# Hybrid two-layer model on one core: one pool of nine weight slots for the experts; norm, projection and logits by token half

**Trace summary.** How to read it: one execution, slowest core, us unless ns; L and a number is a source line. 1 busy time by engine, 2 the same in 40 slices (tenths; PEclk the granted TensorE clock), 3 DMA queues, 4 the chain that set the end, 5 groups by cost and what they waited for, 6 DMA issues and landing times.

```text
span 885.6 us, 11117 instructions
## 1 busy us (share of the span) xinstructions
PE 802.8 (91%) x4464; PEld 466.3 (53%) x4464; DVE 273.4 (31%) x779; ACT 172.0 (19%) x408; POOL 56.2 (6%) x49
## 2 busy tenths in 40 slices
PE   6999999899999999996569999999899999998662
PEld 5887478746444443443238768555644344434331
DVE  2465955615321111211114134332621111111104
ACT  2443131402110100110012125541210011101002
POOL 1020120201100000000004000000200000000001
PEclk9999999999999999998889999999999999999777
DMA  9954223376497999999999620118999699999991
GB/s 311 385 197 175 96 96 126 136 289 249 149 387 280 335 364 395 392 396 392 393 396 361 238 95 24 73 48 321 403 342 379 249 356 390 395 395 392 397 390 52
DMA packets 108990, 248.85 MB, mean 281 GB/s; under 512 B 4936, under 2 KB 7568, under 8 KB 108944
## 3 DMA queue, kind: packets, MB, share of 16 engines
q1 hardware_dynamic: 103808, 241.18, 73.6%
q0 software_dynamic: 1456, 5.26, 1.7%
q10 hardware_dynamic: 3680, 1.77, 0.8%
HBM read 247.13 MB, written 1.06 MB: 280 GB/s over the span
## 4 chain that ended last, share of the span: by engine, by line
PE 72%; DMA 10%; DVE 7%; SPq 6%; issue 2%; ACT 1%; POOL 1%; ACTq 0%; POOLq 0%; PEldq 0%; DVEq 0%
PE bank L889 17%; PE bank L574 16%; DMA ring<-in_moe_w_up 8%; PE bank L921 7%; SPq L463 6%; PE bank L871 5%; PE bank L931 4%; PE bank L1161 3%; PE bank L825 3%; DMA ring<-in_moe_w_down 2%; PE bank L1149 2%; PE bank L583 2%; PE bank L947 1%; PE bank L548 1%; PE bank L554 1%
## 5 line engine op out<-in xcount | busy, mean ns | idle before, releaser
L1207 ACT ACTIVATE arena<-bank 128x512 f32<-128x512 f32 (+6 forms) x154 | 71.7, 471 | 528.1 <-PE bank L889 164.1
L889 PE MATMUL bank<-ring,arena 128*64 128x512 f32 x704 | 155.1, 594 | 2.3 <-DMA ring<-in_moe_w_up 2.3
L574 PE MATMUL bank<-xT,ring 128*128 128x256 f32 x640 | 142.7, 381 | 0.4 <-ACT xT L1207 0.3
L574 PEld LDWEIGHTS bank<-xT,ring 128*128 128x128 f32 x640 | 120.2, 190 | 18.2 <-issue 2.4
L889 PEld LDWEIGHTS bank<-ring,arena 128*64 128x64 f32 x704 | 50.3, 137 | 99.7 <-issue 98.2
L947 PE MATMUL bank<-ring,arena 128*32 128x256 f32 x512 | 43.3, 512 | 36.5 <-DMA ring<-in_moe_w_up 32.1
L921 PE MATMUL bank<-ring,arena 128*64 128x512 f32 x320 | 72.7, 596 | 0.0
L1944 DVE COPY arena<-bank 64x512 f32<-64x512 f32 x24 | 16.7, 694 | 134.3 <-PE bank L921 134.3
L871 PEld LDWEIGHTS bank<-arena,xN 128*128 128x128 f32 x448 | 53.0, 192 | 6.6 <-issue 4.8
L2161 POOL TENSOR_TENSOR xN<-xN,arena 128x512 f32<-128x512 f32 x14 | 19.9, 1432 | 575.4 <-DVE xN L1766 575.4
L871 PE MATMUL bank<-arena,xN 128*128 128x128 f32 x448 | 54.4, 275 | 1.4 <-ACT arena L1207 1.4
(11 more groups left out here) (231 smaller groups left out, 757.6 us busy)
## 6 DMA issues: line engine op xcount, KB each, us to landing
ring<-in_moe_w_gate SPq DMA_DIRECT2D x30, 2048.0 KB, 14.3
ring<-in_moe_w_up SPq DMA_DIRECT2D x30, 2048.0 KB, 16.1
ring<-in_moe_w_down SPq DMA_DIRECT2D x28, 2048.0 KB, 17.8
ring<-in_a_w_in SPq DMA_DIRECT2D x7, 2048.0 KB, 20.4
ring<-in_b_w_kv SPq DMA_DIRECT2D x4, 2048.0 KB, 21.4
ring<-in_a_w_out SPq DMA_DIRECT2D x2, 2048.0 KB, 8.0
arena<-in_moe_w_gate SPq DMA_DIRECT2D x2, 2048.0 KB, 8.6
arena<-in_moe_w_up SPq DMA_DIRECT2D x2, 2048.0 KB, 14.8
```

What stands on the lines that cost most here:

```text
L574: last = pe.matmul(ps(name, i)[:, 0:T], slot(n)[:, kc, ct * P:(ct + 1) * P], xT[:, kc, :], start=kc == 0, stop=kc == KC - 1)
L889: last = pe.matmul(GU[par][64 * half:64 * half + 64, :], xeT[:, kc, par * CAP:(par + 1) * CAP], w[:, :, kc, 256 * half:256 * half + 256], ...
L1207: return act.activation(out_, in_, f, **kw)
```

**Old kernel.**

| what | value |
|---|---|
| median of three runs | 893.57 us |
| profiled execution: its time, its span | 887.88 us, 885.6 us |
| granted TensorE clock, mean | 0.965 |
| PE (TensorE) busy | 802.8 us (91%) |
| DVE, ACT, POOL busy | 273.4, 172.0, 56.2 us |
| HBM read | 247.13 MB, 280 GB/s over the span |
| a pair of ordinary experts on PE, from one gate and up (L889) at 252.26 us to the same of the next pair at 281.12 us | 28.86 us |
| loads of gate matrices by L463: size, median from issue to landing | 2,048 KB, 14.3 us |

**Task.**

```python
h = gated_deltanet_mixer(x, ...)      # layer 0: x @ w_in, conv, recurrence, rms_norm(o) * silu(z), @ w_out
h = diff_attention_mixer(x, ...)      # layer 1: q, k, v, softmax difference, rms_norm(o), @ w_out
x = layer_norm(DN_ALPHA * x + h, ln_w[l, 0], ln_b[l, 0])
y = grouped_moe(x, ...)
x = layer_norm(DN_ALPHA * x + y, ln_w[l, 1], ln_b[l, 1])

def grouped_moe(x, router_w, router_b, w_gate, w_up, w_down):
    probs = softmax(x @ router_w + router_b)          # 16 experts in 4 groups, best group, top 2 in it
    ...
    for e in range(16):
        h = silu(x @ w_gate[e]) * (x @ w_up[e])       # 1024 -> 512
        y = y + gate[..., e:e + 1] * (h @ w_down[e])  # 512 -> 1024
```

**Change tried.** The ring and the three arena slots become one pool of nine. A table made while the program is built (`settle`) says for every load which slot it takes and whose last use it waits for. In each expert stage loads take slots in the order in which they come free, those of expert 2 among them; gate and up may lie in any two slots, read with a stride. The eight loads of attention's weights use the six slots 3 to 8. TensorE's loop over pairs is written out, the other engines keep theirs. Ahead of both expert stages the layer norm, the transposes of x and the logits go by halves of 128 tokens, and in the first layer so do the norm of the heads and the projection.

```diff
-        ring = sb("ring", [P, RING, SLOT])
...
-        arena = sb("arena", [P, 19456])
+        arena = sb("arena", [P, 7168 + POOL * SLOT])
...
-        ovw = view(7168, 3, SLOT)
+        pool9 = view(7168, POOL, SLOT)
+        ovw = pool9[:, 0:3, :]
...
-        def gate_at(e):
-            return (0, 2, None, 6, 8)[e] if e < 5 else 3 * e - 5
-        def down_at(e):
-            return (4, 5, None, None)[e] if e < 4 else 3 * e if e < NE - 1 else 3 * NE - 5
-        def slot(n):
-            return ring[:, n % RING, :].rearrange("p (k n) -> p k n", k=KC)
+        home, held, times = {}, [None] * POOL, [0] * POOL
+        previous = {}
+        def settle(key, s):
+            times[s] += 1
+            home[key], previous[key], held[s] = (s, 16 * times[s]), held[s], key
+        def settle_experts(layer, gate0, gate1, down0, down1):
+            fixed = {0: gate0, 1: gate1, OWN: (1, 2)}
+            for e in (0, 1, OWN):
+                for part, s in zip("gu", sorted(fixed[e])):
+                    settle((layer, part, e), s)
+            for e, s in ((0, down0), (1, down1), (OWN, 0)):
+                settle((layer, "d", e), s)
+            used = []
+            for e in range(0, NE, 2):
+                used += [(layer, "g", 0), (layer, "u", 0)] if e == 0 else []
+                used += [(layer, "g", e + 1), (layer, "u", e + 1), (layer, "d", e)]
+                used += [(layer, "g", e + 2), (layer, "u", e + 2)] if e + 2 < NE else []
+                used += [(layer, "d", e + 1)] if e + 1 != SPARE else []
+            later = iter(used)
+            for e in range(FIXED - 1, NE):
+                pair = sorted(home[next(later)][0] for _ in range(2))
+                for part, s in zip("gu", pair):
+                    settle((layer, part, e), s)
+                if e > FIXED:
+                    settle((layer, "d", e - 1), home[next(later)][0])
+            settle((layer, "d", NE - 1), home[next(later)][0])
+            return used
+        for n in range(10):
+            settle(n, 3 + n % RING)
+        used = settle_experts(0, (home[4][0], home[5][0]), (home[6][0], home[7][0]), home[8][0], home[9][0])
+        left = sorted(range(3, POOL), key=lambda s: used.index(held[s]))
+        for j in range(8):
+            settle(BASE_B + j, left[j % RING])
+        at_b = [home[BASE_B + j][0] for j in range(8)]
+        settle_experts(1, (at_b[2], at_b[3]), (at_b[4], at_b[5]), at_b[6], at_b[7])
+        def after_load(eng, key):
+            s, count = home[key]
+            eng.wait_ge(slot_loaded[s], count)
+        def slot(key, k=KC):
+            return pool9[:, home[key][0], :].rearrange("p (k n) -> p k n", k=k)
+        def gate_and_up(layer, e):
+            a, b = home[layer, "g", e][0], home[layer, "u", e][0]
+            return pool9[:, a:b + 1:b - a, :].rearrange("p s (k n) -> p s k n", k=KC)
...
-            def wait_released(n):
-                if n < BASE_M0:
-                    n -= BASE_A
-                    last = (("qk", 4 * n + 3) if n < 2 else ("qk2", 4 * n - 5) if n < 4 else ("zz", 2 * n - 7) if n < 6
-                            else ("vch", 4 * n - 21) if n < 8 else ("ya", n - 6))
-                    wait_full(sp, *last)
-                elif n < BASE_B or n >= BASE_M1:
-                    layer, base = (0, BASE_M0) if n < BASE_B else (1, BASE_M1)
-                    for e in range(NE):
-                        if e != OWN and n - base in (gate_at(e), gate_at(e) + 1):
-                            sp.wait_ge(moe_sems[layer]["gu_done"], e + 1)
-                        if n - base == down_at(e):
-                            sp.wait_ge(moe_sems[layer]["down_done"], e + 1)
+            def wait_free(key):
+                last = previous[key]
+                if last is None:
+                    return
+                if not isinstance(last, int):
+                    layer, part, e = last
+                    sp.wait_ge(moe_sems[layer]["down_done" if part == "d" else "gu_done"], e + 1)
+                elif last < BASE_B:
+                    n = last
+                    wait_full(sp, *(("qk", 4 * n + 3) if n < 2 else ("qk2", 4 * n - 5) if n < 4 else ("zz", 2 * n - 7) if n < 6
+                                    else ("vch", 4 * n - 21) if n < 8 else ("ya", n - 6)))
                 else:
-                    n -= BASE_B
-                    last = (("q", 3), ("k", 3), ("v", 1), ("q2", 3), ("k2", 3), ("v2", 1), ("yb", 2), ("yb", 3))[n]
-                    wait_full(sp, *last)
+                    wait_full(sp, *(("q", 3), ("k", 3), ("v", 1), ("q2", 3), ("k2", 3), ("v2", 1), ("yb", 2), ("yb", 3))[last - BASE_B])
             def stream(n, src):
-                if n >= RING:
-                    wait_released(n - RING)
-                sp.dma_start(slot(n), src).then_inc(ring_loaded[n % RING], 16)
+                wait_free(n)
+                sp.dma_start(slot(n), src).then_inc(slot_loaded[home[n][0]], 16)
...
-                first_use(0, 0, 1)
+                def both(e):
+                    if e >= FIXED:
+                        which[layer, e] = sp.value_load(turn[0:1, e - FIXED:e - FIXED + 1], min_val=FIXED, max_val=NE - 1)
+                    expert_load(layer, "g", e)
+                    expert_load(layer, "u", e)
+                both(0)
                 if layer == 0:
-                    first_use(1, 0, 1)
+                    both(1)
                     for i in range(2):
                         wait_emptied(sp, "o1", i)
                 else:
                     wait_full(sp, "av", 2 * HB - 1)
-                own_expert(0, 1, ld_own_gu)
-                own_expert(1, 2, ld_own_gu)
+                both(OWN)
                 for i in range(4):
                     wait_full(sp, "oTb" if layer else "oTa", i)
                 spare_down(0, oN[:, :, :])
                 if layer == 1:
-                    first_use(1, 0, 1)
-                first_use(0, 2)
-                first_use(1, 2)
+                    both(1)
+                expert_load(layer, "d", 0)
+                expert_load(layer, "d", 1)
                 if layer == 0:
                     for i in range(4):
                         wait_full(sp, "ya", i)
-                    sp.wait_ge(Sm["first_normed"], 2)
-                    sp.wait_ge(Sm["o_normed"], 2)
-                own_expert(2, 0, ld_own_down)
+                    sp.wait_ge(Sm["first_normed"], 1)
+                    sp.wait_ge(Sm["o_normed"], 3)
+                expert_load(layer, "d", OWN)
                 wait_full(sp, f"lg{layer}")
                 spare_down(1, xTh)
-                first_use(3, 0, 1)
+                both(SPARE)
                 sp.wait_ge(Sm["order_ready"], layer + 1)
-                first_use(4, 0, 1)
-                for e in range(5, NE - 1):
-                    first_use(e, 0, 1)
-                    first_use(e - 1, 2)
-                first_use(NE - 1, 0, 1)
-                first_use(NE - 2, 2)
-                first_use(NE - 1, 2)
...
-            def transpose_x(r):
-                if r:
-                    before_fill(pe, f"xT{r}", 3)
-                    stay_warm((6, 12, 6)[r - 1], 7)
-                    for i in range(4):
-                        wait_emptied(pe, ("ya", "y0", "yb")[r - 1], i)
+            def transpose_x():
                 for i in range(4):
-                    transposes(f"xT{r}", i, [xN[:, tt, kc * P:(kc + 1) * P] for kc in (2 * i, 2 * i + 1) for tt in range(TT)])
+                    transposes("xT0", i, [xN[:, tt, kc * P:(kc + 1) * P] for kc in (2 * i, 2 * i + 1) for tt in range(TT)])
+            def turn_x(r, tt):
+                for i in (2 * tt, 2 * tt + 1):
+                    wait_emptied(pe, ("ya", "y0", "yb")[r - 1], i)
+                    transposes(f"xT{r}", i, [xN[:, tt, kc * P:(kc + 1) * P] for kc in range(4 * (i % 2), 4 * (i % 2) + 4)])
...
-            def project_out(base, src, oname):
-                residual(f"y{oname}")
-                before_fill(pe, "oTa", 3)
-                for i in range(4):
-                    if i % 2 == 0:
-                        stay_warm((3, 1)[i // 2], 7)
-                    pe.wait_ge(Sm["first_normed"], 1 + i // 2)
-                    pe.wait_ge(Sm["o_normed"], 1 + i // 2)
-                    transposes(f"oT{oname}", i, [oN[:, tt, kc * P:(kc + 1) * P] for kc in (2 * i, 2 * i + 1) for tt in range(TT)])
-                for i in range(4):
-                    wait_emptied(pe, f"oT{oname}", i)
-                for n in range(2):
-                    after_load(pe, base + n)
-                    for tt in range(TT):
-                        i = 2 * tt + n
-                        for kc in range(KC):
-                            last = pe.matmul(ps(f"y{oname}", i)[:, :], src[:, kc, tt * P:(tt + 1) * P],
-                                             slot(base + n)[:, kc, :], start=False, stop=kc == KC - 1)
-                        last.then_inc(full[where[f"y{oname}", i][0]], 1)
-            project_out(BASE_A + 8, oT, "a")
```

(205 more changed lines are left out.)

182 lines of the change are left out of this document (60 added, 122 removed).

**Outcome.** The kernel now needs 2.7% less time.

| what | before | after |
|---|---|---|
| median, us | 891.72 (4 runs, 889.21 to 894.18) | 868.06 (4 runs, 863.81 to 871.05) |
| ratio, 95% interval | | 0.9729 (0.9689 to 0.9769) |
| profiled execution: time, span, us | 887.88, 885.6 | 868.21, 866.2 |
| granted TensorE clock, mean | 0.965 | 0.966 |
| PE busy, us | 802.8 (91%) | 797.5 (92%) |

A forecast was written before the change was run, and what follows sets the result against it. The prediction took DMA's weight loads to bound the end of both expert stages. From 893.6 us it took 25 us there and 8 us ahead of them, giving 861, stated as 862 for uneven landing of loads; range 853 to 875.

The forecast's parts named there:

- What bounds the stages: Both expert stages: each ends when its last weight load lands; only DMA time below rate after first freed slots moves it.
- The size of that term: Both expert stages: refilling expert 2's slots sooner saves 14 us in the first, 11 in the second, 25 together.
- The halves: Ahead of the stages: earlier projection about 5 us, half of transposes and logits 1 to 2 in each layer, together 8.
- The strongest way to the other side: TensorE's unrolled pairs: four additional bodies each wait 14.3 us for instructions, costing 57 us, near 918 us; slower had chance 0.02.

**Why the prediction was right in direction and range, and its sum too large.**

The forecast was 862 us with a range of 853 to 875, from 25 us in the two expert stages and 8 us ahead of them, off a time before of 893.57 us; 868.06 us was measured, 23.7 us less than before.

**What bounds the stages: right, and the main cause.** The forecast said that DMA ends an expert stage, so that only time in which it runs below its rate, after the first slots come free, can be won. That is shown: with the pool of nine slots alone the kernel took 873.23 us beside 891.84, 18.6 us less, and from the first freed slot to the landing of the last up matrix both stages took 198 us instead of 208, at 386 instead of 368 GB/s, the bytes of the first being the same (76.5 MB). With the order by token half alone the stages kept their 208 us and 368 to 370 GB/s. The slots of expert 2 had lain idle after their one use; filling them again lets three more loads run while TensorE works on the early experts, and the last weights land sooner by the time won. That slots were lacking, and not their order, is read from the trace before, where loads that had to wait (at 251.85, 262.75, 269.62 and 288.18 us) were issued within 0.2 us of the end of the matmuls that freed their slots; more slots were not run without the rest of the pool. By the Trainium skill (HBM Reference, Specifications (TRN2)) a core that streams alone gets well above its share of about 358 GB/s; the trace agrees, with 393 GB/s from 330 to 430 us after the change.

**The size of that term: too large, the step that missed.** The forecast took the whole shortfall against 395 GB/s as won: 14 and 11 us, 25 together, all of it on the path. Measured were 9.7 and 8.8 us in the traces. Over the true lengths the shortfall before was 207.9 us x (1 - 368/395) = 14.2 us, in each stage; after the change 198.2 x (1 - 386/395) = 4.5 and 198.8 x (1 - 388/395) = 3.5 us are still there. (The first closes on the 9.7 us; in the second the stretch holds 77.1 MB instead of 76.4, which is the 1.9 us by which it does not.) The queue is in order and the load at its head waited for the later of two slots: 296 GB/s from 256 to 262 us, 355 from 655 to 670. With the sooner slot's load issued first these stretches ran at 387 and 389 GB/s and the stages took 1.5 and 0.9 us less. A busy DMA moved 393 GB/s from 330 to 430 us and not 395, which is 1 us over a stage. And the start costs: from 230 to 240 us the mean was 114 GB/s, which is 2.9 us of transfer at 395, while the first slot had been free for the last 5.1 us, so about 2 us went there. The last two are read from the trace and were not tested.

**The halves: the size was met alone, in part by luck, and was smaller beside the pool.** The forecast was 8 us: about 5 from the earlier projection and 1 to 2 from half of the transposes and logits lying behind it in the first layer, and 1 to 2 in the second. Alone, the halves took the time from 891.84 to 883.87 us, 8.0 less, with an interval of 5 to 10. In its trace the stretch up to the first freed slot is 5.4 us shorter (the projection ended 4.2 us sooner, and from there to the first expert's gate and up it took 20.8 instead of 22.0 us), that of the second layer 1.4. With the 1.0 us lost before attention's q projection, which the forecast did not have, the trace gives less than 8, so the match is closer than the steps are. Against the pool alone, the whole change is 5.2 us faster (868.06 and 873.23), and the two gains alone, 18.6 and 8.0, add up to 2.9 us more than the 23.7 measured, which is within the intervals. The order by halves came together with another way of computing the norm of the heads (ScalarE sums the squares, GpSimd keeps half of its scaling), and no run parts the two.

In the trace of the whole change the first stretch is only 3.2 us shorter. TensorE's granted clock was 0.50 to 0.52 from 217 to 224 us there, half of full speed (1.2 of 2.4 GHz), over the ranks (small matmuls that number each expert's tokens) and the first gathers, which are on the path. Before, it was 0.77 and 0.66 from 214 to 220 us and back at 1.00 from 220 on, so the slow part fell on idle matmuls (their result is not read) while VectorE computed the routing. All six traces have a slow part of 3 to 7 us in the first layer, between the logits and the first gathers; what it costs depends on the work that it falls on. Eight idle matmuls ahead of the ranks, where TensorE had stood idle for 2.0 us, did not settle where it comes from: the slow part of that trace lay ahead of them, they took 3.62 us and kept the ranks waiting for 3.0, and the time, 866.64 us, can't be told from 868.06. The Trainium skill (TensorE: Matmul & The Clock Gate, Part 1) says that the clock follows how busy TensorE has been recently, and that in two runs of one kernel full speed can come after a different number of matmuls. The halves alone and the whole change, with the same work in this stretch but the slow part from about 211 us in one (0.60 from 210 to 214) and from 217 us in the other, agree with the second. For the first, what the traces show is what TensorE did before a fall: in the kernel before it was busy for all of the 3.70 us up to 215.7 us, with transposes and 32 matmuls of 16 columns; after the change it had stood idle for 2.0 us.

**What the forecast did not have.** The transposes of x ahead of attention now take eight smaller scalings per engine instead of four (2.64 us on VectorE, was 1.90) with nothing to hide them behind. From the start of the transposes to q it takes 4.07 us instead of 3.35, which is 0.7 of the 1.0 us by which the stretch up to q is longer; with the halves alone it is the same 1.0, with the pool alone 0.2.

**The strongest way to the other side: did not come.** The unrolled loop was feared to wait for its instructions behind the weight loads. The loop held the third to the fifth pair, so the 28.86 us between 252.26 and 281.12 us, given for a pair before the change, lie ahead of it. Two gates and ups one pair apart inside it, in the second stage, of the kernel before (L889) and after (L905):

```profile
720.90 7.09 PE L889 MATMUL bank<-ring,arena 128*64 128x512 f32 x32
...
749.77 7.09 PE L889 MATMUL bank<-ring,arena 128*64 128x512 f32 x32
```

```profile
709.29 7.09 PE L905 MATMUL bank<-arena 128*64 128x512 f32 x32
...
738.15 7.09 PE L905 MATMUL bank<-arena 128*64 128x512 f32 x32
```

The loop's pair took 28.87 us, the written-out one 28.86, and after the change no wait of TensorE in the stage is for anything but weights (14.1 us) and two small operands (0.7 us each). The loop was not changed by itself, so this rests on the trace.

**What to carry to other kernels.**

In a stage that DMA ends, count the time in which it is below its rate between the first freed buffer and the last load: that is what more buffers can win, however busy TensorE looks (busy 93.31 of 94 us in the stretch with the hole, before the change), less what start, order and the real rate leave, here 4.5 of 14.2 us in the first stage. In an in-order queue, let the load whose buffer comes free first go first.

**What the runs showed of the hardware that was not expected.**

The slow clock in the routing fell on different work in traces of kernels whose work there was equal: 68.8 us up to the first freed slot with the halves alone and 71.0 with the whole change, a spread of 2.2 us. Up to the second half's logits the two traces agree within 0.02 us (209.52 and 209.50), at the first expert's gate and up they are 2.2 us apart (225.58 and 227.80), and all that differs between is where the clock was at half. A gain of a few microseconds ahead of the stages can't be read from one execution. The clock was also low at the end of both stages, where TensorE waits for weights (0.55 from 430 to 440 us and 0.66 from 830 to 840 us after the change): the last small expert's gate and up took 6.54 us in the first stage, while the first small expert's took 3.66.
